# Order and width of matmuls in the last pair of each projection, and other places for building the diagonal tap weights

### Which function is being tuned?

```python
for i in range(DEPTH):                                   # DEPTH = 2
    x = layer_norm(ALPHA * x + 0.5 * swiglu(x, ffn1_w_gu[i], ffn1_w_down[i]), ...)
    if i % 2 == 0:
        y, qm = gla_mix(x @ gla_w_in, ...)               # gated linear attention
    else:
        y, qm = conv_mix(x @ conv_w_in, ...)             # depthwise convolution of 31 taps
    m = mem_attention(qm, mem, mem_w_kv[i])
    x = layer_norm(ALPHA * x + jnp.concatenate([y, m], axis=-1) @ w_out, ...)
    x = layer_norm(ALPHA * x + 0.5 * swiglu(x, ffn2_w_gu[i], ffn2_w_down[i]), ...)

def swiglu(x, w_gu, w_down):                             # D_FF = 2816
    a, b = jnp.split(x @ w_gu, 2, axis=-1)
    return (jax.nn.silu(a) * b) @ w_down
```

### What was edited?

In `down_halves` the first two chunks are multiplied over all 512 tokens into the banks of the first half, and the second half begins in its own banks with the third chunk; VectorE therefore adds the first half's banks at full width. In `out_halves` the first half's memory parts of a step are issued before the wait for the mixer's weights. The first three diagonal batches are built as before; the other five are built one in each down phase of layers 0, 1 and 2 and one in each plain phase of layers 1 and 2, and a store moves only the taps of its group. The core of the diff:

```diff
-DIAG_PAIR = [3, 5, 7]
+DIAG_FIRST = 3
@@ SyncE, ffn
-                    sp.dma_start(diag_dram[d // 2, d % 2], diag_tmp[:, :, :].bitcast(F32)).then_inc(diag_stored, 16)
+                    kc = TAPS_K[d // 2]
+                    sp.dma_start(diag_dram[d // 2, d % 2, :, 0:kc, :], diag_tmp[:, 0:kc, :].bitcast(F32)).then_inc(diag_stored, 16)
...
-                        if i - 1 in DIAG_PAIR:
-                            diagonal_store(3 + DIAG_PAIR.index(i - 1))
...
                         gate_and_up(1)
+                        diagonal_store(DIAG_FIRST + 2 * f - 1)
                         gate_and_up(2)
                         sp.wait_ge(x_ready, x_base((LN_GLA_OUT, LN_FFN[1])[f - 1]) + DK)
+                        sp.wait_ge(diag_stored, 16 * (DIAG_FIRST + 2 * f))
                         early_load(0)
...
-                if f == 0:
-                    diagonal_store(6)
                 down_loads(0, (2, 3))
-                if f == 0:
-                    diagonal_store(7)
+                if f < 3:
+                    diagonal_store(DIAG_FIRST + 2 * f)
@@ GpSimd
-                if i in DIAG_PAIR:
-                    diagonal(3 + DIAG_PAIR.index(i))
-            for d in (6, 7):
-                diagonal(d)
+            def diagonal_in_down(f):
+                pool.wait_ge(mul_done, gated_by(f, FK // 2))
+                if f:
+                    pool.wait_ge(early_stored, 16 * (EARLY * f + 1))
+                diagonal(DIAG_FIRST + 2 * f)
+
+            diagonal_in_down(0)
             norm(LN_FFN[0])
...
             norm(LN_GLA_OUT)
+            diagonal(DIAG_FIRST + 1)
             all_weight_sums(1)
+            diagonal_in_down(1)
             norm(LN_FFN[1])
+            diagonal(DIAG_FIRST + 3)
             all_weight_sums(2)
+            diagonal_in_down(2)
             norm(LN_FFN[2])
@@ ScalarE, out_proj
                     nc.scalar.copy(a_spare(ln)[:, 0, A_K * i:A_K * i + A_K, :], raw[:, i, 0:A_K, :]).then_inc(hi_ready, 1)
-                shift_copy(ln)
+                    if i == 0 and ln == LN_GLA_OUT:
+                        shift_copy(ln)
+                if ln != LN_GLA_OUT:
+                    shift_copy(ln)
@@ VectorE, half_block
-                nc.vector.scalar_tensor_tensor(out=u[:, d, tok], in0=bank[banks[h][d - HALVED[ln]]][:, tok], scalar=coef,
-                                               in1=u[:, d, tok], op0=ALU.mult, op1=ALU.add).then_inc(y_half, 1)
+                read = tok
+                if HALVED[ln] == 6 and h == 0:
+                    read = slice(0, SEQ)
+                elif HALVED[ln] == 6:
+                    dve.wait_ge(y_half, half_no(ln, 0, d) + 1)
+                nc.vector.scalar_tensor_tensor(out=u[:, d, read], in0=bank[banks[h][d - HALVED[ln]]][:, read], scalar=coef,
+                                               in1=u[:, d, read], op0=ALU.mult, op1=ALU.add).then_inc(y_half, 1)
@@ VectorE, residual_ffn
-                        if f == 0 and p == 0:
-                            dve.wait_ge(diag_stored, 16 * 2 * len(TAPS_K))
+                        if f < 3 and p == 0:
+                            dve.wait_ge(diag_stored, 16 * (DIAG_FIRST + 2 * f + 1))
@@ TensorE
+            def mm3_whole(to, w_hi, w_lo, k, t, hi, lo, k_in, start):
+
+                w = slice(t * P, t * P + P)
+                nc.tensor.matmul(to[:, :], w_hi[:, k, w], hi[:, k_in, :], start=start, stop=False, skip_group_check=True)
+                nc.tensor.matmul(to[:, :], w_hi[:, k, w], lo[:, k_in, :], start=False, stop=False, skip_group_check=True)
+                return nc.tensor.matmul(to[:, :], w_lo[:, k, w], hi[:, k_in, :], start=False, stop=False, skip_group_check=True)
@@ TensorE, down_halves
+                def whole(c):
+                    k0 = sum(DOWN_K[:c])
+                    pe.wait_ge(lo_ready, n + c + 1)
+                    if c == 0:
+                        pe.wait_ge(y_evac, Y_BASE[ln] + 2)
+                    for t in range(2):
+                        for k in range(k0, k0 + DOWN_K[c]):
+                            last = mm3_whole(bank[DOWN_BANKS[3][0][t]], whi[:, c], wlo[:, c], k - k0, t, h_hi, h_lo, k, k == 0)
+                    last.then_inc(w_used, 1)
+
                 def part(h, c):
...
-                    if c == 0:
-                        pe.wait_ge(y_evac, Y_BASE[ln] + (4 if h else 2))
+                    if h == 1 and c == 2:
+                        pe.wait_ge(y_evac, Y_BASE[ln] + 4)
...
-                            last = mm3_half(h, bank[DOWN_BANKS[3][h][t]], w_hi, w_lo, k - k0, t, h_hi, h_lo, k, k == 0,
+                            last = mm3_half(h, bank[DOWN_BANKS[3][h][t]], w_hi, w_lo, k - k0, t, h_hi, h_lo, k,
+                                            h == 1 and c == 2 and k == k0,
                                             k == FK - 1)
...
-                for c in range(2):
-                    part(0, c)
-                    part(1, c)
+                whole(0)
+                whole(1)
@@ TensorE, out_halves
-                        pe.wait_ge(lo_ready, n0 + 7 + p)
+                        def memory_part(t):
+                            for k in range(A_K):
+                                mm3_half(h, bank[OUT_BANKS[2][h][2 * p + t]], spare[:, 0, A_K * p:A_K * p + A_K],
+                                         spare[:, 1, A_K * p:A_K * p + A_K], k, t, mo_hi, mo_lo, k, h == 0 and k == 0, False)
+
                         if h == 0:
+                            pe.wait_ge(lo_ready, n0 + 5 + p)
                             pe.wait_ge(y_evac, Y_BASE[ln] + 2 * p + 2)
+                            memory_part(0)
+                            memory_part(1)
+                            pe.wait_ge(lo_ready, n0 + 7 + p)
...
                             to = bank[OUT_BANKS[2][h][2 * p + t]]
-                            for k in range(A_K):
-                                mm3_half(h, to, spare[:, 0, A_K * p:A_K * p + A_K], spare[:, 1, A_K * p:A_K * p + A_K], k, t,
-                                         mo_hi, mo_lo, k, h == 0 and k == 0, False)
+                            if h:
+                                memory_part(t)
```

More of the change, by code:

```diff
@@ L622, in diagonal @@
                 last.then_inc(diag_built, 1)
-            for d in range(3):
+            for d in range(DIAG_FIRST):
                 diagonal(d)
```

### Where does the old version spend its time?

The page is one execution under the profiler, slowest core; times in us unless marked ns, Lnnn a source line. Parts: engine busy times, 40 slices in busy tenths (PEclk is TensorE's granted clock), DMA queues, the critical chain, the costliest instruction groups (busy, mean ns, idle before and its releaser), DMA issues.

```text
span 2036.8 us, 34356 instructions
## 1 busy us (share of the span) xinstructions
PE 2017.1 (99%) x13509; PEld 1853.0 (91%) x13509; DVE 1356.9 (67%) x1843; ACT 810.6 (40%) x1165; POOL 807.3 (40%) x513
## 2 busy tenths in 40 slices
PE   9999999999999999999999999999999999999998
PEld 9899998988988899999899999989887799999887
DVE  4477774554435768777456888746899986767645
ACT  5433352263423344444235444423353434433422
POOL 1588830033313348881015888001100435887000
PEclk9999999999999999999999999999999999999999
DMA  7533333332201234543332545323644222332232
GB/s 252 207 124 124 124 129 104 99 106 83 63 32 63 93 114 146 164 154 103 99 109 93 165 144 165 106 96 99 186 124 176 92 95 84 103 103 93 92 102 86
DMA packets 229514, 239.14 MB, mean 117 GB/s; under 512 B 5999, under 2 KB 222189, under 8 KB 227628
## 3 DMA queue, kind: packets, MB, share of 16 engines
q1 hardware_dynamic: 228780, 235.68, 35.4%
q10 hardware_dynamic: 640, 2.16, 0.3%
HBM read 215.80 MB, written 22.02 MB: 117 GB/s over the span
## 4 chain that ended last, share of the span: by engine, by line
PE 90%; POOL 3%; DVE 2%; ACT 2%; issue 1%; DMA 1%; DVEq 0%; ACTq 0%; POOLq 0%
PE bank L1834 12%; PE bank L1835 11%; PE bank L1836 11%; PE bank L1963 11%; PE bank L1965 11%; PE bank L1964 11%; PE bank L1845 4%; PE bank L1846 4%; PE bank L1847 4%; PE bank L1917 1%; POOL wlo L532 1%; ACT whi L711 1%; PE bank L1922 1%; PE bank L2269 1%; PE bank L2270 1%
## 5 line engine op out<-in xcount | busy, mean ns | idle before, releaser
L711 ACT CAST whi<-raw 128x2048 fp32r<-128x2048 f32 (+3 forms) x190 | 322.0, 1696 | 862.9 <-POOL scratch L593 433.8
L1173 DVE TENSOR_TENSOR wlo<-raw,whi 128x2048 fp32r<-128x2048 f32 (+2 forms) x164 | 354.7, 2163 | 234.5 <-ACT whi L711 234.0
L570 POOL TENSOR_TENSOR tiny<-tiny 128x2 f32<-128x2 f32 (+1 forms) x13 | 9.4, 726 | 570.1 <-DVE tiny L1448 570.1
L589 POOL TENSOR_TENSOR raw<-raw 128x512 f32<-128x512 f32 x72 | 221.3, 3074 | 0.0
L1834 PE MATMUL bank<-h_hi,whi 128*128 128x512 f32 x528 | 207.1, 392 | 0.0
L1835 PE MATMUL bank<-h_lo,whi 128*128 128x512 f32 x528 | 205.5, 389 | 0.0
L1836 PE MATMUL bank<-h_hi,wlo 128*128 128x512 f32 x528 | 205.5, 389 | 0.0
L593 POOL TENSOR_TENSOR scratch<-raw,s 128x512 f32<-128x512 f32 x72 | 152.9, 2124 | 48.6 <-DVE ex_lo L1180 48.6
L1963 PE MATMUL bank<-t_hi,whi 128*128 128x256 f32 x576 | 163.6, 284 | 1.4 <-DVE bank L1240 1.4
L1963 PE MATMUL bank<-t_hi,ex_hi 128*128 128x256 f32 x576 | 163.7, 284 | 0.5 <-DVE ex_lo L1182 0.5
L1964 PE MATMUL bank<-xlo,whi 128*128 128x256 f32 x576 | 163.0, 283 | 0.0
(11 more groups left out here) (363 smaller groups left out, 5936.1 us busy)
## 6 DMA issues: line engine op xcount, KB each, us to landing
raw<-in_ffn_w_gu_dram SPq DMA_DIRECT2D x88, 1024.0 KB, 4.9
raw<-in_ffn_w_down_dram SPq DMA_DIRECT2D x32, 896.0 KB, 4.9
raw<-in_ffn_w_down_dram SPq DMA_DIRECT2D x32, 512.0 KB, 3.4
raw<-in_gla_w_in_dram SPq DMA_DIRECT2D x14, 1024.0 KB, 5.1
early_raw<-in_conv_w_in_dram SPq DMA_DIRECT2D x18, 512.0 KB, 4.3
lo_scratch<-early_lo SPq DMA_DIRECT2D x18, 512.0 KB, 3.2
diag_scratch<-diag_tmp SPq DMA_DIRECT2D x8, 1024.0 KB, 7.8
raw<-in_conv_w_in_dram SPq DMA_DIRECT2D x16, 512.0 KB, 5.3
```

What stands on the lines that cost most here:

```text
L589: nc.gpsimd.tensor_tensor(a21, a21, a11, ALU.add).then_inc(w_sum, 1)
L711: nc.scalar.copy(whi[:, s, 0:kc, 0:width], raw[:, s, 0:kc, 0:width]).then_inc(hi_ready, 1)
L1173: nc.vector.tensor_tensor(wlo[:, s, 0:kc, 0:width], raw[:, s, 0:kc, 0:width], whi[:, s, 0:kc, 0:width].bitcast(F32), ALU.subtract).then_in ...
```

### What were the times without the change?

| | |
|---|---|
| time, median of 3 | 2041.74 us (2039.04 to 2043.75) |
| profiled execution | 2038.48 us |
| its span | 2036.8 us |
| TensorE matmuls busy | 2017.1 us, 99% |
| VectorE, ScalarE, GpSimd busy | 1356.9 us, 810.6 us, 807.3 us |
| chain that ended last | TensorE 90%, GpSimd 3%, VectorE 2%, ScalarE 2% |
| store of a diagonal batch, 1024 KB, x8 | 7.8 us from issue to landing |

### What was predicted before the run?

TensorE, busy for 99% of the span, was taken as the bound; 2.6 (down pair) + 3.8 (output pairs) + 1.2 (diagonals) = 7.6 us, so 2041.7 - 7.6 = 2034 us, between 2029 and 2040.

### Faster or slower?

Change in run time: +0.27%.

The changed kernel takes 2047.20 us (median of 11 runs, 2044.28 to 2049.24), the kernel before in the same rounds 2041.33 us (11 runs, 2039.04 to 2045.66). The ratio is 1.0027 with a 95% interval of 1.0019 to 1.0035: 5.9 us slower, small but clear. The profiled execution took 2046.2 us.

The account below looks back on a forecast made before the run.

Parts of the forecast that it names:

- a batch hides in GpSimd's wait: Later layers: GpSimd waits 15.55 us before its first weight sum, which was claimed to hide a moved diagonal batch.
- The rival: Two layers: 1 MB store delays third gate and up loads, up to 7 us each, about 2047 us; slower: chance 0.06.
- The down pair at full width: Down phases: 48 full-width matmuls per layer replace 96 halves, saving 0.65 us, 2.6 us over four layers.
- Layer 0's loop: First feed-forward loop: removing three GpSimd batches gives back 0.9 us, perhaps 1.5 us with refills; 1.2 us in the sum.
- The output pairs: Mixer outputs: memory parts first remove TensorE waits of 1.32, 1.34 and 1.14 us, 3.8 us; VectorE may hand back about one.

### Why was the prediction wrong?

The main cause: the five moved batches of diagonal weights run on GpSimd beside operations of VectorE that TensorE needs next, and hold these up. With the diagonals back in their old places, and all else of the change kept, the kernel took 2037.31 us against 2043.51 us for the kernel before beside it; with the change whole it took 2047.20 us against 2041.33 us. So the rest of the change gains about 6 us and the move of the batches loses 10 to 12 us, even with what it gives back in the first loop. It is GpSimd's work on the batches that costs, not their stores: with that work cut to one tap per batch and the stores left whole, the kernel took 2033.82 us.

**The step that failed: a batch hides in GpSimd's wait.** The prediction took GpSimd's idle time before the first weight sum in the later layers, 15.55 us, as room for a batch. That time is idle on GpSimd alone. VectorE works through it without a gap, on the chain that ends GpSimd's wait, and GpSimd's work beside it is not free of cost. In layer 1 the batch ran from 732.86 for 4.31 us, VectorE's two sums beside it took 5.32 us instead of 2.48 us, the next weights' low half came late, and TensorE stood idle 1.39 us at 740.60. The plain phases of layers 1 and 2 became 1.6 us longer each, and shrinking the builds took that away.

**A term that was missing: the down phases.** The prediction put no price on the batches there. They begin when the last hidden block is multiplied, just when VectorE starts the low halves that the first down matmuls wait for. In layer 1 two subtractions beside the batch's two products took 2.17 us each, the others 0.68 us. TensorE waited 1.88 us in layer 0, 1.45 and 0.43 us in layer 1, 1.46 and 0.46 us in layer 2. Letting the batch begin after those subtractions gave 2040.03 us against 2043.51 us before, 7 to 9 us better than the change as it was. The trace of the kernel before had the collision already: near the end of the first loop such a subtraction took 2.17 us beside the last batch (from 283.44 us), and TensorE stood idle 0.88 us at 286.61.

**The rival, right in time and wrong in cause.** The prediction named 2047 us (its own sum, 2034 and twice 7 us, gives 2048) as the strongest way to the other side, by a 1 MB store of 7.8 us to landing that holds the weight loads back. That the time is the one measured is luck: with all stores kept and the builds cut the loss is gone. The stores there move 896 KB and that of layer 1 landed after 3.5 us. The third pair's loads did come 3 us later in layer 1 (740.48 against 737.45 us), but they waited for VectorE's subtraction, late by the slowed sums, and not for the store. Only with the batch of the down phase begun later did the store's place in the queue cost something: loads behind it left late, and TensorE waited 1.43 us in layer 1 and 0.45 us in layer 0.

**The down pair at full width: right.** Two chunks multiplied at full width were to give 0.65 us per layer; layer 3, without a batch, has 137.44 us from the start of its down phase to the end, before 138.08 us. VectorE's wider reads cost nothing that shows.

**Layer 0's loop: right in kind, too small.** Taking three batches out of the first loop was to give 1.2 us, read from TensorE's idle time between 107.5 and 280 us; the loop takes 181.6 us, before 184.9 us, so 3.3 us. Two things were missed. Five batches left the loop, which ends at 288.15 us, and its largest stall, the 0.88 us at 286.61 that follows the last of them, lies behind the stretch that was read. And idle time is no full measure of a stall: a matmul is busy for 0.28 us, but the next normally starts after 0.12 us. What the distances between starts in this loop have beyond 0.12 us adds up to 3.5 us before and 0.2 us after, while the idle time before was 1.8 us.

**The output pairs: right in kind, half in size.** Putting the products of the memory attention first was to take away three waits of TensorE, 3.8 us in all, of which VectorE might hand back about one; measured were 0.9 us at the gated mixer and 1.0 us at the convolution. The three waits went, but TensorE arrives earlier at what follows, and new ones of 1.95 us in all stand there. The timeline of TensorE in the kernel after:

```profile
685.16 0.35 PE L1859 MATMUL bank<-mo_hi_g,a_spare_g 128*128 128x256 f32 x1 [0.78 <-DVE u L1337]
...
689.05 0.39 PE L1859 MATMUL bank<-y_hi,whi 128*128 128x256 f32 x1 [0.78 <-POOL wlo L531]
...
1650.69 0.36 PE L1859 MATMUL bank<-mo_hi_c,a_spare_c 128*128 128x256 f32 x1 [0.39 <-DVE u L1337]
```

The first and third wait for VectorE to empty the banks of the pair before, the second for GpSimd's low half. At the gated mixer the same collision is at work, read from the traces only and not tried by itself: ScalarE's shift copy now comes earlier, so VectorE's residual runs beside the first four of GpSimd's low parts of the memory weights, which take 4.18 us instead of 2.83 us and pass the delay on to the next load.

What stays open: the loop of layer 1 is longer than before (181.7 us) in every changed kernel: 182.8 us with the change whole, 182.8 us with the diagonals put back, 183.8 us with the builds cut. TensorE's stalls lie at other places in the last two, and no run shows why. The loop of layer 2 is 0.9 us longer with the change whole and about as before without the batches. The plain batches were not taken out alone.

The Trainium skill, page "SBUF — State Buffer", section "Who interferes with whom", says that a VectorE instruction with two SBUF inputs contends with a GpSimd instruction that reads SBUF, and that the second to issue waits. The trace agrees in that each side waits out whole operations of the other: a subtraction took 2.17 us in place of 0.68 us, and a product of the batch 2.60 and 2.13 us, against 1.68 us with no VectorE operation beside it (the second product when the batch begins later). The runs show the slowdown and that it goes with the overlap; that the shared port is what does it rests on the page.

### What carries over to other kernels?

Idle time of GpSimd is not by itself room for GpSimd work: look at what VectorE does in the same microseconds, and whether TensorE waits for it next. Where such work must go into a phase, a wait that lets VectorE's urgent operations pass first can be worth more than the place itself; here one wait was worth 7 to 9 us. Look then at what the program puts behind that work: here weight loads stood behind the late store. And when an engine's waits are taken away one by one, price the next wait in the line: here half of the expected gain at the output pairs went into it.

### What did the runs show of the hardware that was not expected?

A short stall cost more than its length in the one profile of the kernel after. Right behind TensorE's 1.88 us wait in layer 0's down phase its clock fell to half for a while. The busy times by stretch of the kernel after, and then of the kernel with the builds shrunk (us, busy us and counts by engine, granted clock, DMA share, GB/s):

```profile
287.00:299.00 12.00, 10.12 (x38) 7.93 (x37) 12.00 (x13) 9.24 (x16) 4.75 (x2) 0.86 0.44 164
```

```profile
287.00:299.00 12.00, 12.00 (x54) 9.94 (x54) 12.00 (x17) 11.14 (x18) 2.03 (x2) 1.00 0.61 208
```

A mean granted clock of 0.86 over 12 us is 12 x 0.14 = 1.7 us of TensorE time lost, about as much as the wait itself. Matmuls of 512 columns start 0.43 us apart there, against 0.23 us at full clock, that is 1.2 against 2.4 GHz. The waits of 1.45 and 1.46 us in layers 1 and 2 were not followed by such a fall in this trace.

In the gated attention the clock fell too, twice (0.83 from 440 to 450 us, 0.94 from 610 to 640 us), which cost 3.4 us by the same working; as a wait of 1.55 us that the kernel before has at 471.44 us is gone, the stage is only 1.4 us longer. The second fall stands in the profiles of all three experiments, with the diagonals put back too (0.94 from 610 to 640 us), the first only in that with the builds cut. So the batches are not what brings the second. The profile of the kernel before has neither, but it is a single one with a mean clock of 0.999, where 15 runs of that kernel beside the experiments have 0.996 to 0.999; whether the change has a part in these falls is not shown.
